# In the first of three block matrices, the product on the raw fourth quarter moves from seventh to third place, and eight gate units are placed anew

## The edit

In matrix 0 the order of the seven products goes from 1, 2, 6, 7, 5, 4, 3 to 1, 2, 3, 6, 7, 5, 4 (3 is the product on the raw fourth quarter of the tokens). Products 1, 6, 7 and 4 go to `wk`, products 2, 3 and 5 to `pt`; the fifth product's result, now in sixth place, is added to two staging buffers. VectorE forms the sums for product 3 and eight sums of tokens (`t_sum`) before it empties the second product's banks. All eight gate units go through banks 2 and 3 of `pt`, at new steps, and the logarithm work stands at new places in the programs of ScalarE and VectorE. The orders of matrices 1 and 2 stay.

```diff
-B_ORDER = (1, 2, 6, 7, 5, 4, 3)
+B_ORDERS = ((1, 2, 3, 6, 7, 5, 4), (1, 2, 6, 7, 5, 4, 3), (1, 2, 6, 7, 5, 4, 3))
...
-        return wk[:, q, :] if i in (0, 2, 3, 5) else bank(q)
+        return wk[:, q, :] if B_ORDERS[e // 7][e % 7] in (1, 6, 7, 4) else bank(q)
...
# GpSimd
-            if g == 8:
+            if g == 12:
                 second_low(0)
...
# ScalarE
-        piece_high(0)
-        piece_high(1)
-        quarter_hi(8)
-        piece_high(2)
-        quarter_hi(9)
-        piece_high(3)
-        quarter_hi(10)
-        quarter_hi(11)
+        quarter_hi(8)
+        quarter_hi(9)
+        piece_high(0)
+        quarter_hi(10)
+        piece_high(1)
+        quarter_hi(11)
+        piece_high(2)
+        piece_high(3)
+        quarter_hi(12)
         gate_weights()
...
# VectorE
             if e == 5:
-                dve.wait_ge(put_e, PUT_E + 16)
...
+                dve.wait_ge(k_dve, K_DVE + k_dve_count(4, q))
+                for buf in (st_b, st_a):
+                    TT(out=buf[:, q, :], in0=buf[:, q, :], in1=k_bank_of(e, q), op=ALU.add).then_inc(k_dve, 1)
+                return
...
-        for n in range(4, 8):
-            t_sum(n)
         for q in range(4):
             value_step(0, q)
-        for n in range(8, 16):
+        for s in range(4):
+            fourth_sum(0, s)
+        for n in range(4, 12):
             t_sum(n)
         for q in range(4):
             value_step(1, q)
-
-        for s in range(4):
-            fourth_sum(0, s)
+        for n in range(12, 16):
+            t_sum(n)
...
         for q in range(4):
             value_step(5, q)
-        z_min(2)
-        z_less(2)
+        for s in range(4):
+            third_sum(1, s)
+        for i in (2, 3):
+            z_min(i)
+            z_less(i)
         for q in range(4):
             value_step(6, q)
...
# TensorE
-            evacuated(pe, e - {3: 1, 4: 3}.get(i, 2), q)
+            evacuated(pe, e - ({2: 1, 3: 3, 4: 1, 5: 3, 6: 2, 7: 1, 8: 3} if e < 9 else {10: 1, 11: 3, 17: 1, 18: 3}).get(e, 2), q)
...
-        Z_AT = {(2, 13): 0, (3, 7): 1, (6, 0): 2, (7, 0): 3, (9, 0): 4, (9, 10): 5, (10, 4): 6, (13, 0): 7}
-        CU_AT = {(3, 6): 0, (3, 15): 1, (6, 9): 2, (7, 9): 3, (9, 9): 4, (10, 3): 5, (10, 13): 6, (13, 9): 7}
+        Z_AT = {(3, 4): 0, (3, 14): 1, (6, 0): 2, (6, 10): 3, (7, 4): 4, (9, 0): 5, (9, 10): 6, (10, 4): 7}
+        CU_AT = {(3, 13): 0, (4, 9): 1, (6, 9): 2, (7, 3): 3, (7, 13): 4, (9, 9): 5, (10, 3): 6, (10, 13): 7}
```

More of the change, by code:

```diff
@@ L376, in k_factor @@
         m, i = divmod(e, 7)
-        p = B_ORDER[i]
+        p = B_ORDERS[m][i]
         return k_raw(m, {1: 11, 2: 12, 6: 11, 7: 21, 5: 11, 4: 22, 3: 12}[p], s) if p == 2 else k_part(
@@ L384, in k_operand, with k_bank_of @@
                 6: (bth, btl, 4, 1), 7: (bth, btl, 0, 1)}[p]
-    def k_bank_of(i, q):
-        return wk[:, q, :] if i in (0, 2, 3, 5) else bank(q)
+    def k_bank_of(e, q):
+        return wk[:, q, :] if B_ORDERS[e // 7][e % 7] in (1, 6, 7, 4) else bank(q)
     def k_dve_count(e, q):
         m, i = divmod(e, 7)
-        return (4 * i, 28 + 4 * (1, 4, 6).index(i) if m == 1 else 0, 40 + 4 * i)[m] + q + 1
+        if m == 0:
+            return 20 + 2 * q + 2 if i == 5 else 4 * i + 4 * (i == 6) + q + 1
+        return (32 + 4 * (1, 4, 6).index(i) if m == 1 else 44 + 4 * i) + q + 1
     def k_act_count(e, q):
@@ L670, in _ @@
         quarter_load(0, 12, kraw12[:, 4:8, cols(0)], 12)
[L672 to L675, removed]
+        sp.wait_ge(k_dve, K_DVE + k_dve_count(1, 3))
+        value_put(st_e, 0, 0, put_e)
+        sp.wait_ge(k_lo, K_LO + 12)
+        quarter_load(1, 12, kq[12][:], 12)
+        sp.wait_ge(k_lo, K_LO + 16)
+        quarter_load(0, 21, kq[11][:], 11)
+        sp.wait_ge(k_lo, K_LO + 20)
+        quarter_load(1, 21, kq[21][:], 21)
+        sp.wait_ge(k_lo, K_LO + 24)
+        quarter_load(1, 11, kq[11][:], 11)
+        sp.wait_ge(k_dve, K_DVE + k_dve_count(5, 3))
+        value_put(st_b, 1, 1, put_b)
+        value_put(st_a, 1, 0, put_a)
+        sp.wait_ge(k_lo, K_LO + 28)
+        quarter_load(1, 22, kq[22][:], 22)
+        sp.wait_ge(k_dve, K_DVE + k_dve_count(6, 3))
+        value_put(st_e, 0, 1, put_e)
+        sp.dma_start(vbias[:], brow_d[1:2, :].to_broadcast([P, D])).then_inc(bias_in, 16)
+        for m in range(1, B_MATRICES):
             if m == 1:
@@ L688, in _ @@
             sp.wait_ge(k_dve, K_DVE + k_dve_count(7 * m + 4, 3))
[L689 to L692, removed]
+            key_put(st_b, 1, 1, put_b)
             sp.wait_ge(k_lo, K_LO + 28 * m + 24)
             quarter_load(m + 1, 22, kq[22][:], 22)
[L695 to L701, removed]
+            sp.wait_ge(k_act, K_ACT + k_act_count(12, 3))
+            key_put(st_e, 1, 0, put_e)
             sp.wait_ge(k_lo, K_LO + 28 * m + 28)
@@ L704, in _ @@
             sp.wait_ge(k_dve, K_DVE + k_dve_count(7 * m + 6, 3))
[L705 to L708, removed]
+            key_put(st_a, 0, 1, put_a)
         sp.wait_ge(k_lo, K_LO + 28 * 2 + 16)
@@ L960, in _ @@
         for g in range(28 * B_MATRICES):
-            if g == 8:
+            if g == 12:
                 second_low(0)
-            if 8 <= g < 11:
-                second_low(g - 7)
+            if 12 <= g < 15:
+                second_low(g - 11)
             quarter_lo(g)
@@ L1513, in z_bank @@
         def z_bank(i):
-            return wk[:, 2, :] if i in (2, 7) else bank(2)
+            return bank(2)
         def cu_bank(i):
-            return wk[:, 3, :] if i in (2, 7) else bank(3)
+            return bank(3)
         def z_log(i):
@@ L1546, in key_copy @@
             t = q + 4 * (i in (3, 5))
-            A({0: st_e, 2: st_a, 3: st_b, 5: st_e}[i][:, q, :], k_bank_of(i, q), ACT.Identity, scale=V("qk_s", t),
+            A({0: st_e, 2: st_a, 3: st_b, 5: st_e}[i][:, q, :], k_bank_of(e, q), ACT.Identity, scale=V("qk_s", t),
               bias=V("qk_b", t)).then_inc(k_act, 1)
@@ L1590, in _ @@
             piece_high(n)
-        quarter_hi(12)
+        for g in range(13, 16):
+            quarter_hi(g)
         piece_high(8)
         piece_high(9)
-        quarter_hi(13)
+        z_log(0)
+        quarter_hi(16)
+        quarter_hi(17)
         piece_high(10)
         piece_high(11)
[L1597 to L1602, removed]
         cu_store(0)
-        z_log(1)
         quarter_hi(18)
         quarter_hi(19)
-        cu_store(1)
+        z_log(1)
         for n in range(12, 16):
             piece_high(n)
-        for g in range(20, 28):
+        quarter_hi(20)
+        quarter_hi(21)
+        cu_store(1)
+        for g in range(22, 28):
             quarter_hi(g)
@@ L1616, in _ @@
         cu_store(2)
+        z_log(3)
+        quarter_hi(30)
+        quarter_hi(31)
+        cu_store(3)
+        z_log(4)
         def key_step(e, q):
@@ L1621, in key_step @@
                 key_copy(e, q)
-        quarter_hi(30)
-        quarter_hi(31)
-        z_log(3)
         key_step(7, 0)
         key_step(7, 1)
-        cu_store(3)
+        cu_store(4)
         key_step(7, 2)
@@ L1632, in _ @@
             key_step(8, q)
-        z_log(4)
+        z_log(5)
         key_step(9, 0)
         key_step(9, 1)
-        cu_store(4)
-        z_log(5)
+        cu_store(5)
+        z_log(6)
         key_step(9, 2)
         key_step(9, 3)
-        cu_store(5)
+        cu_store(6)
         key_step(10, 0)
-        z_log(6)
+        z_log(7)
         key_step(10, 1)
         key_step(10, 2)
-        cu_store(6)
+        cu_store(7)
         key_step(10, 3)
-        for e in (11, 12):
+        for e in range(11, 14):
             for q in range(4):
                 key_step(e, q)
[L1650 to L1655, removed]
         act.wait_ge(put_e, PUT_E + 64)
@@ L2514, in z_min @@
             dve.wait_ge(z_act, i * 3 + 1)
-            link(TS(gm_[:], wk[:, 2, :] if i in (2, 7) else bank(2), 0.0, None, ALU.min))
+            link(TS(gm_[:], bank(2), 0.0, None, ALU.min))
         def z_less(i):
@@ L2528, in value_step @@
                 dve.wait_ge(kt_done, KT_DONE + 16)
+            if e == 6:
+                dve.wait_ge(put_e, PUT_E + 16)
             if e == 5:
-                dve.wait_ge(put_e, PUT_E + 16)
[L2531 to L2534, removed]
+                dve.wait_ge(k_dve, K_DVE + k_dve_count(4, q))
+                for buf in (st_b, st_a):
+                    TT(out=buf[:, q, :], in0=buf[:, q, :], in1=k_bank_of(e, q), op=ALU.add).then_inc(k_dve, 1)
+                return
+            out = {0: st_e, 1: st_e, 2: st_a, 3: st_a, 4: st_b, 6: st_e}[e][:, q, :]
+            if e in (1, 3):
+                dve.wait_ge(k_dve, K_DVE + k_dve_count(e - 1, q))
+            other = out if e in (1, 3) else vbias[:, cols(int(e in (4, 6)))]
             TT(out=out, in0=other, in1=k_bank_of(e, q), op=ALU.add).then_inc(k_dve, 1)
@@ L2542, in key_add @@
             out = {1: st_e, 4: st_b, 6: st_a}[i][:, q, :]
-            STT(out=out, in0=k_bank_of(i, q), scalar=V("qk_s", q + 4 * (i == 4)), in1=out, op0=ALU.mult,
```

(50 more changed lines are left out.)

## The program it belongs to

```python
def second_block(x, w_in, b_in, ...):
    p = jnp.einsum('btd,de->bte', h, w_in[l]) + b_in[l]
    a_u, a_v, q, k, v, r, a_low, g_a, g_b = jnp.split(p, SPLIT_POINTS, axis=-1)
    y_a = spatial_gating(a_u, a_v, ...)                       # uses a_v
    log_f = jax.nn.log_sigmoid(a_low @ gla_w_gate2[l] + gla_b_gate[l]) / GLA_GATE_TEMP
    o = gla_chunked(q, k, v, log_f)                           # cumulates log_f over positions
    ...
```

## The kernel as it stood

| | before |
|---|---|
| median of 3 executions | 2397.23 us (2396.31 to 2401.96) |
| profiled execution, its own time | 2392.79 us |
| its span in the profile | 2391.0 us |
| TensorE matmuls busy | 2318.7 us, 97% |
| VectorE busy | 1582.6 us, 66% |
| ScalarE busy | 889.7 us, 37% |
| GpSimd busy | 1166.3 us, 49% |

### Profiler output for the unedited kernel

One profiled execution on the slowest core, in us unless ns is written; L12 is line 12 of the kernel. 1 busy time (PEld: TensorE's weight loads), 2 busy tenths in 40 slices (PEclk: granted clock), 3 DMA queues, 4 the chain that ended last, 5 costly groups with the idle time before them and its releaser, 6 DMA issues.

```text
span 2391.0 us, 33033 instructions
## 1 busy us (share of the span) xinstructions
PE 2318.7 (97%) x12306; PEld 1881.6 (79%) x12306; DVE 1582.6 (66%) x2066; ACT 889.7 (37%) x1383; POOL 1166.3 (49%) x699
## 2 busy tenths in 40 slices
PE   7999999999999998999999999999999999999996
PEld 5787777778888786778878777888777888788885
DVE  6657878876611648435776676656787666876788
ACT  4455464442200324553423323222363333434344
POOL 4355667663443535445233333334465545566664
PEclk9999999999999999999999999999999999999997
DMA  5323333337111353333122222222135444844221
GB/s 214 132 103 113 130 125 108 128 126 262 44 44 53 116 138 118 132 119 129 57 67 70 85 73 66 81 95 70 62 124 181 145 150 154 337 187 169 96 106 71
DMA packets 130087, 285.73 MB, mean 120 GB/s; under 512 B 13601, under 2 KB 49441, under 8 KB 125362
## 3 DMA queue, kind: packets, MB, share of 16 engines
q1 hardware_dynamic: 96672, 230.61, 27.5%
q10 hardware_dynamic: 33298, 53.56, 6.9%
HBM read 205.43 MB, written 78.72 MB: 119 GB/s over the span
## 4 chain that ended last, share of the span: by engine, by line
PE 45%; DVE 8%; issue 3%; DMA 2%; ACT 2%; POOL 1%; DVEq 0%; SPq 0%; ACTq 0%
PE pt L3744 15%; PE pt L3215 11%; PE wk L3744 6%; PE wk L3571 4%; PE pt L3571 3%; DMA eb<-o_d 1%; PE wk L3755 1%; PE wk L3656 1%; DVE darg L2750 1%; PE pt L3231 1%; DVE eb L2832 1%; PE wk L3694 1%; PE wk L3690 1%; PE wk L3689 1%; DVE ea L2834 0%
## 5 line engine op out<-in xcount | busy, mean ns | idle before, releaser
L834 POOL TENSOR_TENSOR w_hi<-w_raw,ones 128x1024 fp32r<-128x1024 f32 x70 | 136.8, 1954 | 542.0 <-PE pt L3215 503.3
L838 POOL TENSOR_TENSOR w_lo<-w_raw,w_hi 128x1024 fp32r<-128x1024 f32 x80 | 217.3, 2716 | 86.7 <-ACT w_hi L1110 65.5
L896 POOL TENSOR_TENSOR xl<-sraw,xh 128x512 fp32r<-128x512 f32 x80 | 137.6, 1730 | 81.0 <-ACT xh L1180 79.7
L979 POOL TENSOR_TENSOR wr_l<-raw,wr_h 128x512 fp32r<-128x512 f32 x80 | 137.0, 1718 | 81.2 <-ACT wr_h L1802 81.2
L3215 PE MATMUL pt<-h,w_hi 128*128 128x512 f32 x512 | 168.1, 409 | 0.0
L3215 PE MATMUL pt<-l,w_hi 128*128 128x512 f32 x512 | 158.5, 391 | 0.0
L3215 PE MATMUL pt<-h,w_lo 128*128 128x512 f32 x512 | 158.2, 390 | 0.0
L949 POOL TENSOR_TENSOR l<-kq,h 128x512 fp32r<-128x512 f32 x64 | 89.2, 1404 | 102.5 <-ACT h L1484 102.5
L979 POOL TENSOR_TENSOR wr_l<-fraw,wr_h 128x512 fp32r<-128x512 f32 x60 | 80.1, 1339 | 91.4 <-ACT wr_h L1802 91.4
L3215 PE MATMUL pt<-xh,w_hi 128*128 128x512 f32 x384 | 119.5, 393 | 0.6 <-ACT ea L1366 0.6
L3215 PE MATMUL pt<-xh,w_lo 128*128 128x512 f32 x384 | 118.7, 390 | 0.0
(11 more groups left out here) (669 smaller groups left out, 6726.1 us busy)
## 6 DMA issues: line engine op xcount, KB each, us to landing
w_raw<-ws_d SPq DMA_DIRECT2D x82, 512.0 KB, 3.4
fx_d<-stg SPq DMA_DIRECT2D x106, 256.0 KB, 2.8
sraw<-ws_d SPq DMA_DIRECT2D x32, 512.0 KB, 5.8
fraw<-ws_d SPq DMA_DIRECT2D x32, 512.0 KB, 5.0
raw<-ws_d SPq DMA_DIRECT2D x32, 512.0 KB, 8.6
kq<-ws_d SPq DMA_DIRECT2D x14, 1024.0 KB, 5.5
xs0f<-fx_d SPq DMA_DIRECT2D x10, 1024.0 KB, 4.9
xs1f<-fx_d SPq DMA_DIRECT2D x9, 1024.0 KB, 4.8
```

The source lines that it names most:

```text
L834: nc.gpsimd.tensor_tensor(out=w_hi[:, u, :], in0=w_raw[:, u, :], in1=zeros, op=ALU.add).then_inc(w_hi_done, 1)
L838: nc.gpsimd.tensor_tensor(out=w_lo[:, u, :], in0=w_raw[:, u, :], in1=w_hi[:, u, :].bitcast(f32), op=ALU.subtract).then_inc(w_split, 1)
L896: nc.gpsimd.tensor_tensor(out=lo, in0=sc_factor(n, SC_ORDER[i]), in1=hi.bitcast(f32), op=ALU.subtract).then_inc(sw_lo, 1)
L979: nc.gpsimd.tensor_tensor(out=low, in0=src, in1=high.bitcast(f32), op=ALU.subtract).then_inc(wl_done, 1)
```

## Measured

About level: a run takes 0.31% more time than it did.

The changed kernel takes 2403.4 us (median of 6 executions, 2401.6 to 2409.47); the kernel before took 2396.14 us beside it (6 executions, 2393.83 to 2401.96). The ratio is 1.0031, with a 95% interval of 1.0020 to 1.0042: slower by about 7 us.

The account below looks back on a forecast made before the run. TensorE was taken to bound the stage, with at most about 10 us to win. Waits of 6 + 3 + 3 + 1 + 3 = 16 us against 8.45 us, less some 2 us, gave about 5 us slower: 2402 us, range 2392 to 2410 us.

Parts of the forecast that it names:

- Product 3 waits for product 2's banks, about 6 us: At product 3's start: VectorE frees product 2's first bank only near 933.5 us, TensorE having finished near 927.5 us.
- its count of sums: On VectorE before emptying product 2: four quarter sums more (3.58 us), four token sums fewer (2.7 us), about even.
- The third product's old waits vanish, 3.8 us: At product 3: waits for token sums, low parts and quarter sums go, about 3.8 of 8.45 us idle.
- Gate units 0, 1 and 2 wait 3, 3 and 1 us: At units 0 to 2: nine to eleven steps give 6.2 to 7.6 us; unit 1 also stands behind four low parts.
- a unit's 9.2 us: Time reckoned for a gate unit from its small matmul to its cumulation, 962.01 - 952.80 us.
- Unit 3 holds VectorE before it empties the seventh product, about 3 us: At the next matrix's start: its opening banks, the seventh product's, are emptied late, about 3 us more waiting.
- Less some 2 us for a shorter clock dip and a small matmul that moves out: Deducted from the stage's added waits: some 2 us if the clock dips less and a small matmul moves out.
- The strongest way to the other side: VectorE, with fewer GpSimd low parts beside it, empties product 2 by 929 us and gate units hide: 2391 us.

Follow-up runs that it names:

- one of three changes: Changed kernel, VectorE's list only: product 2's banks emptied earlier, gate units 0 and 1 before low parts, product 7's banks before unit 3; 2390.43 us, ratio 1.0001.
- all four changes: The kernel with three changes, plus VectorE emptying the third product's banks before the low parts of T3: 2386.12 us, ratio 0.9968 to the kernel before.

## Review

### Why the prediction was right

The forecast was 2402 us, 5 us slower, by waits of 16 us on TensorE against 8.45 us before. Measured were 2403.4 us, about 7 us slower, and 15.47 us of waits. In the profiles the stretch from product 2's first matmul to the next block matrix's first grew from 84.76 to 92.47 us. The main cause of the measured outcome is the order in which VectorE's fixed program lists its work: operand parts which TensorE needs only later (token sums, low parts) stand ahead of what TensorE waits for at once (emptied banks, a gate unit's difference). It costs TensorE 7.0 us more idle time, of a stretch that is 7.71 us longer. With nothing changed but VectorE's list (the order of products, the banks and the places of the gate units kept), the stretch went from 92.47 to 78.56 us and the kernel to 0.9968 of the kernel before (0.9956 to 0.9981). So the new order of products as such is not what makes it slower.

That the sum of waits came within 0.6 us of the forecast is in part luck: two waits were 0.9 us longer than reckoned, and three were shorter by 0.4, 1 and 1.1 us. Of the chances, the largest, 0.52, went to a time within 0.3%; the measured ratio of 1.0031 lies just beyond that line, and its interval (1.0020 to 1.0042) on both sides of it.

Point by point:

- **Product 3 waits for product 2's banks, about 6 us.** Right: 6.91 us, since VectorE empties the first bank only at 938.4 us, behind four quarter sums and eight token sums. The prediction reckoned that VectorE would come to these banks about as late as before, and it did: 17.2 us after product 2's first matmul, against 16.4 us. But the reason is another than its count of sums. The eight token sums took 10.2 us: three took 0.68 us each and the other five about 1.7 us each, while GpSimd made low parts beside them; the eight sums at this place in the kernel before took 7.5 us. At the 0.6 us in which the fast ones follow each other they would have taken some 5 us, so by this estimate about 5 us of the wait are VectorE's slowness beside GpSimd. What the prediction did not see either is that this wait is nearly worthless by itself. With only these banks emptied earlier it fell to 0.62 us, yet 4.52 us turned up in front of gate unit 0's small matmul, which needs product 3's banks, and the stretch stayed at 92.01 us.
- **The third product's old waits vanish, 3.8 us.** Right in sum, and none of it is left: 3.1 us were waits for its low parts; the other 0.7 us was the fourth product's wait for banks that VectorE had not emptied, the same kind of wait that then grew at product 3.
- **Gate units 0, 1 and 2 wait 3, 3 and 1 us.** Nearly right in size (2.59, 3.89 and 0 us in front of their cumulations), but wrong in its reason for unit 0. The prediction took a unit's 9.2 us from one row and held it against the steps between its ends. That time holds two table loads on ScalarE, and it was unit 1's. Unit 0 needs 5.3 us and has the steps for it. With the minimum and difference of units 0 and 1 moved ahead of low parts on VectorE, and the same steps, both waits went to zero and the stretch to 86.26 us. For unit 1 the prediction named the four low parts, and that was the cause.
- **Unit 3 holds VectorE before it empties the seventh product, about 3 us.** Right in mechanism, too large: 1.86 us. With the banks emptied first, as one of three changes, this wait went, and 0.87 us came up just behind it.
- **Less some 2 us for a shorter clock dip and a small matmul that moves out.** This is the term that was mis-sized. The kernel has as many gate matmuls in the stretch as before, and the dip was longer: a granted clock of 0.92 from 930 to 975 us against 0.96, and of 0.94 over the stretch against 0.98. Instead of giving back 2 us it cost another 0.7 us. With it the prediction's sum, 16 - 8.45 - 2 = 5.55 us and put down as about 5, becomes 15.47 - 8.45 + 0.7 = 7.7 us.
- **The strongest way to the other side, VectorE catching up by 929 us and the gate units hidden.** It did not happen with the list as it stands, but it names what was missing. With VectorE's list alone put right, VectorE began to empty product 2 at 927.55 us, the wait in front of product 3 was 1.58 us, no cumulation in the stretch waited, and the kernel was 0.3% faster than before.

What stays open is whether the kernel before, with its order of products, would gain as much from such a list of VectorE; its two gate units waited 4.66 us too. That was not tried. Nor was the seventh product's place ahead of unit 3 tried alone, nor a program of GpSimd that makes its low parts at another time than VectorE its token sums, which might shorten product 3's wait without any change of VectorE's list.

### What to carry to other kernels

When an engine works through a fixed list, sort the list by when the busiest engine needs each result, not by what belongs together: an emptied bank or a short difference ahead of operand parts for the product after next. Price a chain of waits as a whole: taking away its largest wait (6.91 us) alone gained 0.5 us of the stretch, taking away the smaller ones behind it (6.48 us) gained 6.2 us, and only all together gained 13.9 us. A latency read from one row may contain other queues; take it from the links of the chain, operation by operation, before comparing it with the time that the new place gives.

### What the hardware showed that was not expected

**A wait can cost more than its length.** Busy time by stretch of the kernel with all four changes (first row) and of the one with the second and third products' banks alone (columns: stretch, length, busy time of TensorE's matmuls, of its weight loads, of VectorE, ScalarE and GpSimd, granted clock, DMA):

```profile
915.70:994.26 78.56, 74.51 (x321) 57.20 (x320) 60.66 (x80) 40.59 (x63) 40.78 (x26) 1.00 0.35 118
915.39:1005.64 90.25, 79.72 (x321) 59.78 (x320) 61.58 (x79) 42.21 (x65) 42.37 (x28) 0.94 0.30 103
```

In the first, whose longest wait is 1.58 us, the granted clock stayed at 1.00, and the stretch's 321 recorded matmuls took 74.51 us. In the changed kernel the clock fell from 2.4 to 1.2 GHz within the wait of 6.91 us and again behind that of 3.89 us (granted clock 0.50 from 935.2 to 942.0 us and from 979.6 to 982.9 us), but not behind that of 2.59 us (1.00 from 942.1 to 979.5 us). The matmuls after the wait of 6.91 us start 0.43 us apart (939.73, 940.16, 940.58 us), before it 0.23 us apart. The same matmuls took 77.00 us there. They took 79.72 us in the second kernel above, where the clock fell behind waits of 2.35 and 3.49 us: TensorE was busy through the whole of 954.6 to 961.4 us at a granted clock of 0.50, while in the changed kernel it was busy for only 2.83 us from 935.2 to 942.0 us, and the rest of that low clock fell within the wait. So up to 5.2 us hung on the clock, which a sum of idle times does not hold, and the length of a wait alone does not tell how much: 2.35 us brought a fall in one kernel and 2.59 us none in another.

**VectorE and GpSimd slow each other down.** GpSimd's four low parts in the changed kernel, and VectorE's first token sums after GpSimd has stopped at 939.6 us:

```profile
927.27 8.98 POOL L956 TENSOR_TENSOR l<-kq,h 128x512 fp32r<-128x512 f32 x4 [7.36 <-ACT h L1491]
...
940.79 1.28 DVE L2502 TENSOR_TENSOR btf<-x_raw 128x512 f32<-128x512 f32 x2
```

GpSimd's first low part, from 927.27 us, took 3.96 us, and VectorE's three token sums beside it kept to 0.68 us each. From 930.11 us on the two engines start by turns: each of five token sums took 1.64 to 1.76 us and each of GpSimd's low parts about 1.7 us, against 0.68 us for VectorE's sums from 940.79 us, with GpSimd idle, and 1.3 us for GpSimd's low part from 944.22 us. The Trainium skill, page "SBUF — State Buffer", section "Who interferes with whom", says that VectorE and GpSimd share one pair of ports, held by one of them at a time. The slower times of both engines in this trace agree with that, though no run here took GpSimd's work away to show it.
